# Moving the split inputs from 192 to 16 bytes past the weights modulo 256, with no pass of 256 columns in two parts

**Trace summary.** The page is one execution under the profiler, slowest core; times in us unless marked ns, Lnnn a source line. Parts: engine busy times, 40 slices in busy tenths (PEclk is TensorE's granted clock), DMA queues, the critical chain, the costliest instruction groups (busy, mean ns, idle before and its releaser), DMA issues.

```text
span 3398.5 us, 80043 instructions
## 1 busy us (share of the span) xinstructions
PE 3363.6 (99%) x29184; PEld 3321.8 (98%) x29184; DVE 2498.1 (74%) x4441; ACT 1962.4 (58%) x3485; POOL 736.2 (22%) x709
## 2 busy tenths in 40 slices
PE   8999999999999999999999998999999999999999
PEld 7999999999999999999999998999999999999999
DVE  7886688788875555677788878999667776666555
ACT  5466655677755555555545556665565665555554
POOL 1001130377777733555100000000000000000000
PEclk9999999999999999999999999999999999999999
DMA  8967788577787766877988863556455555556565
GB/s 327 337 229 242 254 308 293 162 190 187 187 193 194 192 204 223 268 244 246 340 329 322 332 226 126 174 164 187 162 188 191 187 190 193 191 191 195 189 192 179
DMA packets 234085, 758.61 MB, mean 223 GB/s; under 512 B 60072, under 2 KB 63664, under 8 KB 221104
## 3 DMA queue, kind: packets, MB, share of 16 engines
q1 hardware_dynamic: 167328, 608.57, 53.5%
q0 software_dynamic: 62624, 139.63, 15.1%
q10 hardware_dynamic: 3952, 7.91, 0.6%
HBM read 732.78 MB, written 21.11 MB: 222 GB/s over the span
## 4 chain that ended last, share of the span: by engine, by line
PE 92%; DVE 5%; issue 1%; ACT 1%; DMA 1%; DVEq 0%; SPq 0%; ACTq 0%
PE PS L505 23%; PE PS L511 23%; PE PS L510 22%; PE PS L654 7%; PE PS L664 7%; PE PS L662 7%; DVE wlo L1713 1%; DMA raw<-peer_v_dram 1%; DVE big L1707 0%; PE PS L939 0%; PE PS L764 0%; DVE big L1634 0%; DVE wlo L1563 0%; DVE wlo L1915 0%; PE PS L928 0%
## 5 line engine op out<-in xcount | busy, mean ns | idle before, releaser
L1065 ACT ACTIVATE whi<-raw 128x512 fp32r<-128x512 f32 x1864 | 1156.2, 630 | 1027.8 <-PE PS L511 677.9
L1563 DVE TENSOR_TENSOR wlo<-raw,whi 128x512 fp32r<-128x512 f32 x1480 | 1018.2, 702 | 611.1 <-ACT whi L1065 607.5
L505 PE MATMUL PS<-tok_parts_hi,whi 128*128 128x256 f32 x2048 | 569.7, 278 | 0.9 <-ACT big L1292 0.7
L511 PE MATMUL PS<-tok_parts_hi,wlo 128*128 128x256 f32 x2048 | 568.1, 277 | 0.0
L654 PE MATMUL PS<-whi,ev_parts_hi 128*128 128x256 f32 x2032 | 564.4, 278 | 0.9 <-DVE wlo L1563 0.9
L664 PE MATMUL PS<-whi,ev_parts_lo 128*128 128x256 f32 x2032 | 564.5, 278 | 0.0
L662 PE MATMUL PS<-wlo,ev_parts_hi 128*128 128x256 f32 x2026 | 562.4, 278 | 0.0
L510 PE MATMUL PS<-tok_parts_lo,whi 128*128 128x256 f32 x2030 | 561.5, 277 | 0.0
L1713 DVE TENSOR_TENSOR wlo<-raw,whi 128x512 fp32r<-128x512 f32 x564 | 381.2, 695 | 126.5 <-ACT whi L1156 81.4
L437 POOL DMA_INDIRECT gates_dram<-big x256 | 423.6, 1654 | 207.9 <-issue 94.7
L1156 ACT ACTIVATE whi<-raw 128x512 fp32r<-128x512 f32 x436 | 271.1, 629 | 245.7 <-PE PS L511 238.5
(11 more groups left out here) (555 smaller groups left out, 8212.8 us busy)
## 6 DMA issues: line engine op xcount, KB each, us to landing
raw<-peer_u_dram SPq DMA_DIRECT2D x256, 512.0 KB
raw<-peer_v_dram SPq DMA_DIRECT2D x256, 512.0 KB
raw<-w_in_dram SPq DMA_DIRECT2D x240, 512.0 KB
big<-w_mod_dram POOLq DMA_DIRECT2D x96, 1024.0 KB, 6.4
raw<-w_up_dram SPq DMA_DIRECT2D x176, 512.0 KB
raw<-w_down_dram SPq DMA_DIRECT2D x88, 512.0 KB
raw<-w_out_dram SPq DMA_DIRECT2D x64, 512.0 KB
gates_dram<-late POOLq DMA_DIRECT2D x16, 1024.0 KB, 8.0
```

The lines of the kernel that those rows point to most:

```text
L505: pe.matmul(out, hi, rhi, start=start, stop=False, **more)
L511: return pe.matmul(out, lo, rhi, start=False, stop=stop, **more)
L1065: f(whi[:, m % PAIRS, quarter(q)], raw[:, m % RING, quarter(q)], ACT.Copy).then_inc(hi_ready, 1)
L1563: dv.tensor_tensor(wlo[:, m % PAIRS, quarter(q)], raw[:, m % RING, quarter(q)], whi[:, m % PAIRS, quarter(q)], ALU.subtract).then_inc(lo_r ...
```

**Old kernel.**

| What | Before |
|---|---|
| Time, median of 3 runs | 3398.37 us (3396.56 to 3401.83) |
| Span of the profiled execution | 3398.5 us |
| TensorE busy | 3363.6 us (99%), 29184 matmuls |
| VectorE busy | 2498.1 us (74%) |
| ScalarE busy | 1962.4 us (58%) |
| TensorE on the chain that ended last | 92% |
| Matmuls begun in each 100 us, from 600 to 1600 us | 871, 861, 866, 862, 883, 885, 885, 867, 885, 884 |
| from 1600 to 2600 us | 878, 853, 851, 882, 813, 936, 936, 867, 834, 883 |
| from 2600 to 3300 us | 865, 856, 885, 885, 885, 868, 876 |

**Reference program.**

```python
def first_block(...):   # 16 meta tokens ahead of the 256
    h = h + mixer_sublayer(rms_norm(h, norm_mix), w_in, ..., w_out)    # two kinds of attention
    h = h + peer_sublayer(rms_norm(h, norm_ffn), w_query, sub_keys, u, v)
def peer_sublayer(...):                                  # 16384 experts, 16 chosen for each of 8 heads
    a = gelu(einsum('thkd,td->thk', u[idx], hb))
    return einsum('thk,thkd->td', g * a, v[idx])
def second_block(x, c, ...):
    mod = silu(c) @ w_mod + b_mod
    proj = (rms_norm_2(x, norm1_g) * (1 + sc1) + sh1) @ w_in            # then attention and an S5 scan
    merged = sigmoid(gate_a) * (y_attn @ w_attn_br) + sigmoid(gate_s) * (y_ssm @ w_ssm_br)
    x = x + g1 * (merged @ w_out)
    up = causal_dwconv((rms_norm_2(x, norm2_g) * (1 + sc2) + sh2) @ w_up, conv_w, conv_b)
    return x + g2 * ((silu(gt) * val) @ w_down)
```

**Modification.** The split inputs get other start addresses, 16 in place of 192 bytes past the weights modulo 256 (for `ev`, the loaded operand of peer_v, 240 in place of 64, so that the moving operand is again 16 bytes past the loaded one). The two-part passes and all that selected them go, and the loops that were broken up for them are joined. Each of the 57 places has one hi*lo pass of 256 columns again.

```diff
-        tok_hi, tok_lo = parts("tok_parts", KC, 192)
-        in_hi_, in_lo_ = parts("in_parts", KC, 192)
+        tok_hi, tok_lo = parts("tok_parts", KC, 16)
+        in_hi_, in_lo_ = parts("in_parts", KC, 16)
...
-        up_hi, up_lo = parts("up_parts", KC, 192)
-        dn_hi, dn_lo = parts("dn_parts", 2, 192)
-        ev_hi, ev_lo = parts("ev_parts", 2, 64)
+        up_hi, up_lo = parts("up_parts", KC, 16)
+        dn_hi, dn_lo = parts("dn_parts", 2, 16)
+        ev_hi, ev_lo = parts("ev_parts", 2, 240)
...
-        ask_hi = split_view("ask_hi", at_big + 4 * 8496, KC, SEQ, SEQ)
+        ask_hi = split_view("ask_hi", at_big + 4 * 8452, KC, SEQ, SEQ)
...
-            CUT = 240
-
-            def three(out, hi, lo, rhi, rlo, start, stop, cut=False, **more):
+            def three(out, hi, lo, rhi, rlo, start, stop, **more):
 
                 pe.matmul(out, hi, rhi, start=start, stop=False, **more)
-                if cut:
-                    pe.matmul(out[:, 0:CUT], hi, rlo[:, 0:CUT], start=False, stop=False, **more)
-                    pe.matmul(out[:, CUT:], hi, rlo[:, CUT:], start=False, stop=False, **more)
-                else:
-                    pe.matmul(out, hi, rlo, start=False, stop=False, **more)
+                pe.matmul(out, hi, rlo, start=False, stop=False, **more)
                 return pe.matmul(out, lo, rhi, start=False, stop=stop, **more)
...
-            dense_turn("peer_u", 88, SEQ, 0, mod_after, SPLITS["merged"], cuts=(1,))
-            dense("peer_u", 88, SEQ, (1, 17), cuts=(1,))
+            dense_turn("peer_u", 88, SEQ, 0, mod_after, SPLITS["merged"])
+            dense("peer_u", 88, SEQ, (1, 17))
...
-            spread_tokens("peer_v", N_SUB // 4, 0, (2, 10, 15, 17, 22, 26))
+            spread_tokens("peer_v", N_SUB // 4, 0)
...
-            RESET = (0, 2, 4, 9, 11, 14, 16, 19, 21, 24, 26, 32, 34, 36, 44, 47, 50, 53, 56, 59, 61)
             for c in range(64):
-                dense_step("w_in_2", 216, c, SPLITS["h2"] if c == 0 else None, cut=c in RESET)
+                dense_step("w_in_2", 216, c, SPLITS["h2"] if c == 0 else None)
```

More of the change, by code:

```diff
@@ L123, in parts @@
                     for k, part in enumerate(("_hi", "_lo"))]
-        sb_hi, sb_lo = parts("sb_parts", 8, 192)
-        tok_hi, tok_lo = parts("tok_parts", KC, 192)
-        in_hi_, in_lo_ = parts("in_parts", KC, 192)
-        ya_hi, ya_lo = parts("ya_parts", 8, 192)
-        at_hi, at_lo = parts("at_parts", 8, 8 * SEQ * 4 + 192)
-        mg_hi, mg_lo = parts("mg_parts", 8, 8 * SEQ * 4 + 192)
-        up_hi, up_lo = parts("up_parts", KC, 192)
-        dn_hi, dn_lo = parts("dn_parts", 2, 192)
-        ev_hi, ev_lo = parts("ev_parts", 2, 64)
+        sb_hi, sb_lo = parts("sb_parts", 8, 16)
+        tok_hi, tok_lo = parts("tok_parts", KC, 16)
+        in_hi_, in_lo_ = parts("in_parts", KC, 16)
+        ya_hi, ya_lo = parts("ya_parts", 8, 16)
+        at_hi, at_lo = parts("at_parts", 8, 8 * SEQ * 4 + 16)
+        mg_hi, mg_lo = parts("mg_parts", 8, 8 * SEQ * 4 + 16)
+        up_hi, up_lo = parts("up_parts", KC, 16)
+        dn_hi, dn_lo = parts("dn_parts", 2, 16)
+        ev_hi, ev_lo = parts("ev_parts", 2, 240)
         raw = sb("raw", [P, RING, HALF])
@@ L213, in build @@
         modring_mid, modmid = region(16 * KEYS, 2, D), region(12592, D)
-        ask_hi = split_view("ask_hi", at_big + 4 * 8496, KC, SEQ, SEQ)
-        ask_lo = split_view("ask_lo", at_big + 4 * 14640, KC, SEQ, SEQ)
-        fox_hi = split_view("fox_hi", at_big + 4 * 24304, 8, SEQ, SEQ)
-        fox_lo = split_view("fox_lo", at_big + 4 * 26352, 8, SEQ, SEQ)
+        ask_hi = split_view("ask_hi", at_big + 4 * 8452, KC, SEQ, SEQ)
+        ask_lo = split_view("ask_lo", at_big + 4 * 14660, KC, SEQ, SEQ)
+        fox_hi = split_view("fox_hi", at_big + 4 * 24260, 8, SEQ, SEQ)
+        fox_lo = split_view("fox_lo", at_big + 4 * 26308, 8, SEQ, SEQ)
         hm = region(0, KC, SEQ)
@@ L256, in build @@
         a2_pt = [region(B2 + 2560 + 2560 * k, 2, 2, SEQ) for k in range(2)]
-        ysh = split_view("ysh", at_big + 4 * (B2 + 6192), 8, SEQ, SEQ)
-        ysl = split_view("ysl", at_big + 4 * (B2 + 8240), 8, SEQ, SEQ)
+        ysh = split_view("ysh", at_big + 4 * (B2 + 6148), 8, SEQ, SEQ)
+        ysl = split_view("ysl", at_big + 4 * (B2 + 8196), 8, SEQ, SEQ)
         glug = region(B2, 8, SEQ)
-        mhi = split_view("mhi", at_big + 4 * (8 * SEQ - 16), 8, SEQ, SEQ)
-        mlo = split_view("mlo", at_big + 4 * (16 * SEQ - 16), 8, SEQ, SEQ)
+        mhi = split_view("mhi", at_big + 4 * (8 * SEQ - 60), 8, SEQ, SEQ)
+        mlo = split_view("mlo", at_big + 4 * (16 * SEQ - 60), 8, SEQ, SEQ)
         mtmp = region(B2 + 2048, 2, SEQ)
@@ L500, in _, with dense @@
         def _(pe):
-            CUT = 240
-            def three(out, hi, lo, rhi, rlo, start, stop, cut=False, **more):
+            def three(out, hi, lo, rhi, rlo, start, stop, **more):
                 pe.matmul(out, hi, rhi, start=start, stop=False, **more)
-                if cut:
-                    pe.matmul(out[:, 0:CUT], hi, rlo[:, 0:CUT], start=False, stop=False, **more)
-                    pe.matmul(out[:, CUT:], hi, rlo[:, CUT:], start=False, stop=False, **more)
-                else:
-                    pe.matmul(out, hi, rlo, start=False, stop=False, **more)
+                pe.matmul(out, hi, rlo, start=False, stop=False, **more)
                 return pe.matmul(out, lo, rhi, start=False, stop=stop, **more)
-            def dense(name, chunk0, width, turns=None, inputs=None, cuts=()):
+            def dense(name, chunk0, width, turns=None, inputs=None):
                 first, n = turns or (0, dict(STREAM)[name] // 8)
@@ L519, in dense @@
                 with pe.Fori(first, n) as g:
-                    dense_turn(name, chunk0, width, g, cuts=cuts)
+                    dense_turn(name, chunk0, width, g)
             def sum_squares(of, squared, added):
@@ L547, in head_spread, with dense_turn @@
                 spread_row(PS[:, bank, 0:KEYS - first], n, first, KEYS).then_inc(head_wide, 1)
-            def dense_turn(name, chunk0, width, g, after=None, inputs=None, halves=None, shift=0, tiles=None, cuts=()):
+            def dense_turn(name, chunk0, width, g, after=None, inputs=None, halves=None, shift=0, tiles=None):
                 h0_ = FIRST[name]
@@ L566, in dense_turn @@
                                 last = three(PS[:, (c + shift) % 4, 0:width], whi[:, half, at_], wlo[:, half, at_], hi[:, kc, :], lo[:, kc, :],
-                                             half == 0 and kc == 0, half == 1 and kc == 7, c in cuts and half == 0 and kc == 3)
+                                             half == 0 and kc == 0, half == 1 and kc == 7)
                                 if kc % 4 == 3:
@@ L571, in dense_turn, with dense_step @@
                             after(c)
-            def dense_step(name, chunk0, c, inputs=None, width=SEQ, cut=False):
+            def dense_step(name, chunk0, c, inputs=None, width=SEQ):
                 h0_ = FIRST[name]
@@ L586, in dense_step, with dense_half @@
                                      hi[:, half * 8 + kc, :], lo[:, half * 8 + kc, :],
-                                     half == 0 and kc == 0, half == 1 and kc == 7, cut and half == 0 and kc == 3)
+                                     half == 0 and kc == 0, half == 1 and kc == 7)
                         if kc % 4 == 3:
                             last.then_inc(quarters_used, 1)
-            def dense_half(name, chunk0, hi, lo, cuts=()):
+            def dense_half(name, chunk0, hi, lo):
                 h0_ = FIRST[name]
@@ L601, in dense_half @@
                             last = three(PS[:, (c + 2) % 4, 0:SEQ], whi[:, c % 2, at_], wlo[:, c % 2, at_],
-                                         hi[:, kc, :], lo[:, kc, :], kc == 0, kc == 7, c in cuts and kc == 3)
+                                         hi[:, kc, :], lo[:, kc, :], kc == 0, kc == 7)
                             if kc % 4 == 3:
@@ L608, in spread, with body @@
                 h0_ = FIRST[name]
-                def body(g, opening, cut):
+                def body(g, opening):
                     for b in range(4):
@@ L623, in body, with spread_tokens @@
                                              wlo[:, half, at_], dn_hi[:, b % 2, :], dn_lo[:, b % 2, :],
-                                             opening and b == 0 and mm % 2 == 0, False, cut and b == 1 and mm == 5,
-                                             skip_group_check=True)
+                                             opening and b == 0 and mm % 2 == 0, False, skip_group_check=True)
                                 if m % 4 == 3:
                                     last.then_inc(quarters_used, 1)
[L629 to L635, removed]
+                body(0, True)
+                with pe.Fori(1, turns) as g:
+                    body(g, False)
+            def spread_tokens(name, turns, staged):
                 h0_ = FIRST[name]
```

(29 more changed lines are left out.)

**After the run.** Change in run time: +2.3%.

The kernel after takes 3475.86 us (median, 3470.56 to 3479.78) against 3397.47 us before; the ratio is 1.0232 (95% interval 1.0214 to 1.025). The profiled execution is the fastest of these: a span of 3468.9 us, 70.4 us more than the profile of before.

The account below looks back on a forecast made before the run. The prediction took the distance between TensorE's matmul starts as the bound. Slow slices (21 us plus 3 us for w_in) and two-part passes (6 us) summed to 30 us, giving 3368 us, with 8 chances in 10 for 3345 to 3435 us.

Parts of the forecast that it names:

- What bounds it: Whole kernel: TensorE, busy 99% of the span with 92% of the last chain, sets the end through its matmul start distance.
- if 16 bytes hold the 113 ns level without help: All dense stages: condition that matmuls keep starting 113 ns apart at the new offset without two-part passes; inferred, carrying 30 us.
- The slower outcome that was named: Some 25,000 matmuls stay at 117.5 ns after a wait, losing 110 us less 30, near 3480 us; slower overall 0.26.
- 24 us for the slow slices: peer_u, peer_v, w_down slices below 885 lack about 185 matmuls, some 21 us; 3 us more for second block's w_in.
- the 6 us counted for the two-part passes: At 57 places, a triple with a two-part pass takes 0.45 us against 0.34; removing them saves 6 us.

**Why the prediction was wrong.**

- **What happened.** The change cost 2.3%, 3397.47 to 3475.86 us, because with the inputs 16 bytes from the weights modulo 256 most 256-column matmuls start 116.7 to 120.0 ns apart, where 192 bytes gave 113.3 ns, or 117.8 ns at worst. Such a step from start to start, which a stretch settles on and keeps, is called a level here. With the new addresses alone, two-part passes kept, the kernel took 3472.09 us against 3394.2 us; with the two-part passes alone taken out, 3412.18 us against the same 3394.2 us. With inputs and weights moved together by 16 bytes, so that the distance stayed 192, it took 3384.23 us; moved together with the distance at 16, 3479.05 us. So the distance between the two operands is the main cause, at least 60 of the 78 us, and the lost two-part passes are the other 18 us at most (at 16 bytes they were worth nothing).
- **What bounds it: right.** The forecast took the distance between TensorE's starts for the time, and the levels as set by how the moving operand lies against the load of the next weights. TensorE's busy time grew by 71.2 us (3363.6 to 3434.8) and the span by 70.4 us, at the same granted clock.
- **The step that failed: "if 16 bytes hold the 113 ns level without help".** That condition, that the stream keeps its fast step at the new distance with no two-part passes, carried the whole forecast of 3368 us. Of peer_u, peer_v and w_up only the second half of peer_u had the 113.3 ns step, from 1001 us on, after a 128-column transposition; peer_v ran at 120.0 ns from its beginning and lost 29.0 us, the rest of w_up at 118.7 ns and lost 18.3 us. No buffer in the trace of before lay at 16 bytes. Of the moving inputs with the same distance in every row, the nearest, `early` (for w_up's first 16 pairs of column blocks), at 80 bytes and 258 columns, stepped at 120 ns in that same trace. That was a sign that 113 ns isn't to be had at every address, and it was not weighed.
- **The slower outcome that was named: its time came within 5 us by luck, its mechanism did not hold.** It was that the stream falls to 117.5 ns after a wait and stays there, for 3480 us. That is what happens at 192 bytes without two-part passes: in peer_v 113.3 ns up to some waits of 0.2 to 0.8 us, 117.8 ns from the third of them to the end. At 16 bytes no wait is needed, the levels are others and mostly slower, and no common way leads back: with two-part passes there, peer_u went through 118.7, 120.0, 116.7 and 116.7 ns in turn, while w_query held 113.3 ns.
- **A term that was mis-sized: 24 us for the slow slices.** The forecast counted 66 matmuls missing between 700 and 1000 us in peer_u, 7.5 us, as the slow level. In the trace of before only some 610 of the 2582 steps there are at that level, 117 to 119 ns, and lose 2.7 us; the larger loss is in steps of over 135 ns, at waits and two-part passes, so these windows were not just a mixture of the two levels. In the kernel with everything moved on by 16 bytes, which steps at 113.3 ns between its waits, the windows from 700 to 1000 us begin 857, 863 and 864, no more than the 861, 866 and 862 of before. VectorE is busy there for 258.7 of 300 us before (261.0 in that kernel) and TensorE waits for its splits, so a faster step only makes longer waits, and the slower step of the kernel after (116.7 ns) cost almost nothing: peer_u took 713.9 us before and 714.4 us after. That second figure has luck in it: after the transposition the kernel after had 113.3 ns, while in the kernel moved back as a whole, at the same distance, the step stayed at 117.3 ns and peer_u took 728.1 us. The best kernel, moved on by 16 bytes, with no two-part passes and 113.3 ns in peer_v, w_up and between the waits of peer_u, gained 8.6 us, with w_query some 5 us slower than it need be; the forecast had 30 us. Nor did the 6 us counted for the two-part passes show by themselves: at 16 bytes the kernel took 3472.09 us with them and 3475.86 us without, where taking them out changed the levels as well.
- **A rule by which the change would have done nothing.** In 400 us of peer_v 3522 matmuls begin at a distance of 192 and 3373 at a distance of 16, in two kernels that were moved as a whole by 16 bytes, so it seems, though it is not shown, that the reads of the moving and of the loaded operand do get in each other's way. The Trainium skill, SBUF — State Buffer, section Who interferes with whom, has TensorE read them through two independent ports, and only the port pair of VectorE and GpSimd as a cause of contention; by that rule the distance would be without effect. The measurement decides.

Two things stay open. What inside the chip ties the step to the distance was not tried; the runs show only that the steps go with the distance of the two operands. Nor was it tried why, at a distance of 192, the kernel with all addresses 16 bytes further on keeps 113.3 ns in every large stage (3384.23 us, a spread of 4 us) while the one without that shift falls to 117.8 ns in places (3412.18 us, a spread of 19 us); the shift, the gap that it put between the weight buffers, and chance in where a stage settles are not told apart.

**What to carry to other kernels.**

In a dense stream of loads and matmuls the step from start to start is worth measuring by stage, to a tenth of a nanosecond: 113.3 against 120.0 ns is 6%, and busy shares, clock and durations (0.28 us in both) do not show it. The distance modulo 256 between the moving and the loaded operand is a parameter to be tried on the chip, at one address first, before the measures that hold the old one are removed. And a slice with fewer matmuls than the best is not a slow level until the other engines' share of that slice has been read: where VectorE was busy for 86% of the slice, a faster step bought waits.

**What the runs showed of the hardware that was not expected.**

- For 256 columns of this type at the full clock there are at least five steady steps, 113.3, 116.7, 117.8, 118.7 and 120.0 ns, each kept for thousands of matmuls until something breaks the stream.
- The Trainium skill, TensorE: Matmul & The Clock Gate, section Wait — 56ns, not 53.3ns?, gives warm back-to-back matmuls as their columns at 2.4 GHz and about 2.5 ns more; for 256 columns that is an estimate of 109.2 ns. No dense stage of any kernel here, where new weights are loaded before every matmul, went below 113 ns.
- A single short matmul can move a stream from one level to another, and not in one direction: after the transposition at 1001.44 us the kernel after stepped at 113.3 ns for the remaining 2880 matmuls of peer_u, having stepped at 116.7 ns for some 3200 before it. The same transposition took the kernel before from 113.3 to 117.8 ns, up to its next two-part pass, and left the one with 192 bytes and no two-part passes at 117.8 ns.
- `early`, the input buffer of w_up's first 16 pairs, whose address modulo 256 no kernel changed, went from 120.0 ns to 116.7 ns for 258 columns when the weights moved on by 16 bytes (93.1 to 91.0 us for these pairs): there too it is not the address of the moving operand alone.
